# Input projection, attention, chunk products, inverses, read-out and closing norms of a layer in one program

**Trace summary.** How to read it: one execution, slowest core, us unless ns; L and a number is a source line. 1 busy time by engine, 2 the same in 40 slices (tenths; PEclk the granted TensorE clock), 3 DMA queues, 4 the chain that set the end, 5 groups by cost and what they waited for, 6 DMA issues and landing times. The chain is left out here.

```text
span 2899.8 us, 30821 instructions
## 1 busy us (share of the span) xinstructions
PE 2433.2 (84%) x12640; PEld 1695.8 (58%) x12640; DVE 831.5 (29%) x1546; ACT 410.8 (14%) x880; POOL 20.8 (1%) x21
## 2 busy tenths in 40 slices
PE   8988877566666556567999989999999999899998
PEld 5864742111121111115888858788888886687887
DVE  5345632000010001004342445430144333544001
ACT  2123020000000000002001334110010022432000
POOL 0000000000000000000000000000000000100000
PEclk9998979877778888878999999999999999889999
DMA  9711769999999999999873210285388521104430
GB/s 370 298 52 53 293 246 426 428 428 427 429 428 427 428 428 427 427 428 396 313 259 123 93 59 1 84 345 206 140 314 300 215 73 37 59 1 203 147 129 15
DMA packets 74914, 721.71 MB, mean 249 GB/s; under 512 B 8624, under 2 KB 11696, under 8 KB 13232
## 3 DMA queue, kind: packets, MB, share of 16 engines
q1 hardware_dynamic: 74800, 720.09, 61.4%
HBM read 719.01 MB, written 1.05 MB: 248 GB/s over the span
## 5 line engine op out<-in xcount | busy, mean ns | idle before, releaser
L1522 PE MATMUL bank<-pool 128*128 128x256 f32 x2720 | 595.7, 380 | 7.9 <-ACT pool L1449 7.9
L1522 PEld LDWEIGHTS bank<-pool 128*128 128x128 f32 x2720 | 516.1, 191 | 83.5 <-issue 14.0
L1114 PE MATMUL bank<-pool,moe_x_cur 128*32 128x512 f32 x1792 | 264.5, 726 | 141.5 <-DMA pool<-in_w_expert 141.1
L1554 PE MATMUL bank<-trunk_proj,pool 128*128 128x256 f32 x1408 | 306.4, 379 | 0.0
L1554 PEld LDWEIGHTS bank<-trunk_proj,pool 128*128 128x128 f32 x1408 | 266.6, 190 | 36.6 <-issue 0.8
L1114 PEld LDWEIGHTS bank<-pool,moe_x_cur 128*32 128x32 f32 x1792 | 54.4, 121 | 333.8 <-DMA pool<-in_w_expert 227.3
L1130 PE MATMUL bank<-pool,moe_hidT 128*32 128x512 f32 x896 | 153.2, 821 | 76.3 <-DMA pool<-in_w_expert 67.2
L1732 PE MATMUL bank<-pool 128*128 128x256 f32 x672 | 147.5, 379 | 0.0
L1282 DVE TENSOR_TENSOR moe_hid<-bank,moe_silu 128x512 f32<-128x512 f32 x16 | 11.1, 692 | 450.6 <-ACT moe_silu L1238 450.6
L1732 PEld LDWEIGHTS bank<-pool 128*128 128x128 f32 x672 | 127.5, 190 | 19.8 <-issue 2.6
L1130 PEld LDWEIGHTS bank<-pool,moe_hidT 128*32 128x32 f32 x896 | 29.4, 133 | 180.7 <-DMA pool<-in_w_expert 111.5
(11 more groups left out here) (547 smaller groups left out, 2486.0 us busy)
## 6 DMA issues: line engine op xcount, KB each, us to landing
pool<-in_w_expert SPq DMA_DIRECT2D x168, 2048.0 KB, 35.7
pool<-in_w_ff SPq DMA_DIRECT2D x132, 1024.0 KB, 6.9
pool<-in_w_ada SPq DMA_DIRECT2D x66, 1024.0 KB, 6.5
moe_more<-in_w_expert SPq DMA_DIRECT2D x24, 2048.0 KB, 35.9
pool<-in_w_in SPq DMA_DIRECT2D x40, 1024.0 KB, 4.9
pool<-in_w_mod SPq DMA_DIRECT2D x24, 1024.0 KB, 7.2
pool<-in_w_out SPq DMA_DIRECT2D x10, 1024.0 KB, 10.5
pool<-in_small SPq DMA_DIRECT2D x2, 2560.0 KB, 13.2
```

The lines of the kernel that those rows point to most:

```text
L1114: mm = pe.matmul(ps[b][quarter[g], :], x_cur[:, u], w[:, b, g], start=u == 0, stop=u == up_panels - 1)
L1522: mm = pe.matmul(self.ps[p % 3][:, j * T:(j + 1) * T], w[:, j * KD + k], self.hT[:, k], start=k == 0, stop=k == KD - 1)
L1554: mm = pe.matmul(self.ps[3 + q % 2][:, 0:T], w, x[:, k], start=k == 0, stop=k == nk - 1)
```

**Starting point.**

| what | before |
|---|---|
| median of three runs | 2902.6 us (2889.51 to 2904.64) |
| the profiled execution, its span | 2901.57 us, 2899.8 us |
| TensorE matmul, weight load busy | 2433.2 us (84%), 1695.8 us (58%) |
| VectorE, ScalarE, GpSimd busy | 831.5 us, 410.8 us, 20.8 us |
| mean granted TensorE clock | 0.917 |
| TensorE's idle time at the other stage boundaries of the second layer: attention to products, inverses to read-out, read-out to closing norms | 1.60, 2.07, 2.14 us |
| the same in the first layer, with products to inverses and closing norms to output projection | 1.60, 1.81, 2.14; 3.81, 1.25 us |

**Computes.**

```python
z = modulate_2(rms_norm_2(x), shift, scale) @ w_in     # the input projection
# RWKV-7: a scan over tokens, forward and backward, 4 heads of 64
new = state * w_t - (state @ kk_t) * kka_t + v_t * k_t
y = (head_norm(y) * ln_g + ln_b + bonus) * g
# MLA: 8 heads, 64 + 32 query columns, values of 64
p = softmax(scale * (qn @ kn + qp @ kp));  o = p @ v
# retention: 4 heads, forward and backward
scores = (q @ k) * dmat;  y = silu(gate) * (head_norm(scores @ v) * gn_g)
x = x + gate * (concat(rwkv, mla, retention) @ w_out)
```

**Change tried.** The five stages of `mixers` become one class, `Mixers`, whose instructions follow those of `LayerIn` in the same block, for both layers. The semaphores of the five stages are declared in the merged stage and cleared at its end; some are shared (`loaded`) or dropped. The attention loop places the values' product of a head ahead of a turn and one unit later, in the first block too. Inside `Mixers`: the swap for retention's rotation and the first two scores stand beside the last projection pairs; the transposes to token rows stand in attention's last units; the turns of the inverses stand between the products; the last level of the inverses works on quarters of 64x64; decays, bonus, gains and retention's gate stand between the steps of the inverses; retention's norm stands in the read-out, and ScalarE and VectorE share the copies out of it; the final projection parts take the tiles of RWKV, not of retention, last (in `LayerOut`).

```diff
-                for u in range(len(units) + 4):
+                for u in range(len(units) + 5):
                     if u < len(units):
                         scores(u)
+                    if u >= 6 and u % 2 == 0:
+                        mix((u - 6) // 2)
                     if 3 <= u < len(units) + 3:
                         turn(u - 3)
-                    if u >= 5 and u % 2 == 1:
-                        mix((u - 5) // 2)
...
             in_pair(10)
+            beside_last(pe)
             in_pair(11)
...
+        def tensor_beside(pe):
+            pe.wait_ge(enter.in_out, 10)
+            pe.wait_ge(enter.by_sin, 4)
+            for j in range(2):
+                pe.matmul(ps[6 + j], cst["swap_half"], ret_x[:, 2 * j:2 * j + 2], start=True, stop=True).then_inc(swapped, 1)
+            scores(pe, 0)
+            scores(pe, 1)
...
+                if u == n_units:
+                    pe.wait_ge(exped, 13)
+                    turn_tok(1, ps[0])
...
+            def first(n):
...
+                p, q = halves(n % 4)
+                for j in range(4):
+                    if n < steps - 4:
+                        mm = pe.matmul(part(n % 2, j), off[:, n % 4, j], x_inv[:, n % 4, j], start=True, stop=True)
+                    else:
+                        mm = pe.matmul(part(n % 2, j)[q, p], abT[p, n % 4, j, q], x_inv[p, n % 4, j, p], start=True,
+                                       stop=True)
...
+            for g in range(3):
+                products(g)
+            turn_x(0)
+            turn_x(1)
+            products(3)
+            turn_x(2)
+            turn_x(3)
+            for n in range(steps + 1):
+                if n < steps:
+                    first(n)
+                if n >= 1 and n < steps:
+                    second(n - 1)
+                if 2 <= n < steps - 2:
+                    turn_x(n + 2)
+                if n == 4:
+                    pe.wait_ge(multiplied, 2)
+                    pe.wait_ge(masked, n_products)
+                    head_sums(pe, c, ps[7], bonus).then_inc(bonus_summed, 1)
+            early_out(0)
+            tell(0, False)
+            second(steps - 1)
+            ret_score(0)
+            solve(0)
+            tell(1, False)
+            early_out(1)
+            carry(0)
+            ret_score(1)
+            solve(1)
...
+            pe.wait_ge(negated, 4)
+            pe.wait_ge(out_added, 4)
+            read_chunks(0)
+            pe.wait_ge(ret_out, 2)
+            head_sums(pe, c, mean_bank[1], ret_y).then_inc(meaned, 1)
+            read_chunks(1)
+            pe.wait_ge(squared, 1)
+            head_sums(pe, c, sum_bank[1], n_sq[:, 1]).then_inc(summed, 1)
+            read_states(0)
+            read_states(1)
+            out_part(4, range(2, 6), True)
+            pe.wait_ge(y_by_act, 2)
+            pe.wait_ge(y_by_dve, 2)
+            head_sums(pe, c, mean_bank[0], y).then_inc(meaned, 1)
+            for q in range(5, KD):
+                out_part(q, range(2, 6), True)
+            pe.wait_ge(squared, 2)
+            head_sums(pe, c, sum_bank[0], n_sq[:, 0]).then_inc(summed, 1)
+            pe.wait_ge(ret_done, 1)
+            for q in (4, 5, 6, 7, 0, 1, 2, 3):
+                out_part(q, range(6, 8), q < 4)
...
+                ve.tensor_tensor(xt[p, n % 4, :, q], xt[p, n % 4, :, q], quad(4 + n % 2)[p, :, q], SUB)\
+                    .then_inc(updated, 1)
...
+                between(n)
...
         with Stage(nc, "between") as st:
...
+            mixed = mixers(st, 1, enter)
...
                 @block.tensor
                 def _(pe):
                     leave.tensor(pe)
-                    enter.tensor(pe)
+                    enter.tensor(pe, mixed.tensor_beside)
+                    mixed.tensor(pe)
...
-        mixers(nc, c, ps, ring, cs, proj, tables, vec, xT, mod[:, 40:48], mix, dict(b), mark, w_out_slots, w_out_here[SIDE:], I["w_out_2"][1])
```

More of the change, by code:

```diff
@@ L417, in store @@
                     sc.activation(o[1], ps[6 + h % 2][o[0]:o[0] + HEAD, 0:T], ACT.Copy).then_inc(stored, 1)
-                for u in range(len(units) + 5):
+                for u in range(len(units) + 6):
                     if u < len(units):
@@ L428, in _ @@
                         turn_out(u - 3)
-                    if u >= 6 and u % 2 == 0:
-                        store((u - 6) // 2)
+                    if u >= 7 and u % 2 == 1:
+                        store((u - 7) // 2)
 def sine(ve, link, out, x, tmp, quarter):
@@ L1496, in pe_lead_pair @@
         w = self.slots[0].rearrange("p (b n) -> p b n", n=P)
-        pe.wait_ge(self.loaded[0], 16)
+        pe.wait_ge(self.loaded[0], self.before + 16)
         self.pe_lead(pe, w, m, sums, order).then_inc(self.panel_done, 1)
@@ L1513, in pe_pair @@
         w = self.slots[u].rearrange("p (b n) -> p b n", n=P)
-        pe.wait_ge(self.loaded[u], 16 * (p // SLOTS + 1))
+        pe.wait_ge(self.loaded[u], self.before + 16 * (p // SLOTS + 1))
         if p >= 2:
@@ L1535, in panels @@
     def panels(self):
-        return [(self.slots[u], self.loaded[u], 48) for u in range(SLOTS)]
+        return [(self.slots[u], self.loaded[u], self.before + 48) for u in range(SLOTS)]
     def pe_add(self, pe, q, x, nk, n, panels, norm=None, m=0, ready=None):
@@ L1936, in scalar @@
             pair_out(10)
+            beside_last(sc)
             pair_out(11)
@@ L2629, in head_sums @@
     return pe.matmul(bank[:, 0:512], c["ones_head"], x.rearrange("p a b -> p (a b)"), start=True, stop=True)
[L2632 to L2712, removed]
-            def _(pool):
-                for g in range(4):
-                    first = cst[("level_fwd", "level_bwd")[g // 2]][:, 0]
-                    pool.wait_ge(masked, 8 * g + 2)
-                    pool.tensor_tensor(b["xt"][:, g], b["abT"][:, g], first.unsqueeze(1).broadcast_to([P, 4, P]),
-                                       MUL).then_inc(first_off, 1)
-                    pool.wait_ge(first_off, g + 1)
-                    pool.tensor_tensor(b["xt"][:, g], c["ident"].unsqueeze(1).broadcast_to([P, 4, P]),
-                                       b["xt"][:, g], SUB)
@@ L2725, in invert, with out_bank @@
[L2725 to L2735 removed]
+def out_bank(ps, q):
+    return ps[4 + q // 2][:, q % 2 * T:(q % 2 + 1) * T]
@@ new lines, in __init__ @@
+        full, low_rows, high_rows = slice(0, P), slice(0, HEAD), slice(HEAD, P)
+        halves = lambda g: (low_rows, high_rows) if g // 2 == 0 else (high_rows, low_rows)
+        levels = (cst["level_fwd"], cst["level_bwd"])
+        mask = lambda g, n: levels[g // 2][:, n].unsqueeze(1).broadcast_to([P, 4, P])
+        part = lambda i, j: ps[i][:, j * P:(j + 1) * P]
+        quad = lambda i: ps[i].rearrange("p (a b) -> p a b", b=P)
+        order = [(0, 0), (1, 1), (0, 1), (1, 0)]
+        head = lambda half, pair: slice((2 * pair + half) * HEAD, (2 * pair + half + 1) * HEAD)
@@ new lines, in __init__, with sync @@
+        read_bank = lambda n, half: ps[((0, 2), (1, 5))[n][half]]
+        early_bank = lambda q: ps[(6, 5)[q % 2]]
+        mean_bank, sum_bank = (ps[0], ps[4]), (ps[1], ps[3])
+        normed = (y, ret_y)
+        def sync(sp):
+            for j, (slot, done, count) in enumerate(zip(slots, (enter.in_done, enter.shifted, enter.value_made,
+                                                                enter.value_made), (12, 9, NT, NT))):
+                sp.wait_ge(done, count)
+                sp.dma_start(slot, w_out[j]).then_inc(loaded[j], 16)
@@ new lines, in scores @@
+        def scores(pe, u):
+            h, t = units[u]
+            if t == 0 and h % 2 == 0:
+                pe.wait_ge(enter.q_ready, h // 2 + 1)
+            if u >= 4:
+                pe.wait_ge(exped, u - 3)
+            else:
+                pe.wait_ge(*((enter.in_out, 10), (enter.value_out, NT), (enter.in_out, 11), (enter.in_out, 12))[u])
+            pe.matmul(score_bank(u)[:, 0:T], b["q"][:, h, t * P:(t + 1) * P], b["k"][:, h], start=True, stop=True)\
+                .then_inc(scored, 1)
@@ new lines, in exponent, with scalar_beside, scalar, turn_out @@
+        def exponent(sc, u):
+            sc.wait_ge(lowest, u + 1)
+            if u >= 4:
+                sc.wait_ge(turned, u - 3)
+            sc.activation(prob[:, u % 4], score_bank(u)[:, 0:T], ACT.Exp, bias=low[:, u % 4:u % 4 + 1],
+                          accum_out=tot[:, u % 4:u % 4 + 1]).then_inc(exped, 1)
+        def scalar_beside(sc):
+            exponent(sc, 0)
+            exponent(sc, 1)
+        def scalar(sc):
+            def turn_out(u):
+                h, t = units[u]
+                sc.wait_ge(turned, u + 1)
+                if u >= 4:
+                    sc.wait_ge(mixed, h - 1)
+                sc.activation(probT[:, h % 2, :, t * P:(t + 1) * P],
+                              turn_bank(u)[:, 0:T].rearrange("p (j n) -> p j n", n=P), ACT.Copy).then_inc(copied, 1)
+            def store(h):
+                sc.wait_ge(mixed, h + 1)
```

(198 more changed lines are left out.)

614 lines of the change are left out of this document (284 added, 330 removed).

**After the run.** New time over old: 0.9836, so faster.

The changed kernel takes 2853.16 us (median of four runs, 2845.44 to 2853.48), the kernel before 2900.69 us (four runs, 2889.51 to 2904.64): a ratio of 0.9836, 95% interval 0.9803 to 0.9868, or 47.5 us less. The profiled execution of the changed kernel took 2845.44 us, the shortest of its four, with a span of 2843.6 us, so sums over its stages come out some 9 us better than the medians: the spans of the two profiled executions differ by 56.2 us.

The account below looks back on a forecast made before the run. The prediction took TensorE to bound the region. Its terms, 14 + 12 + 6 + 8 - 4 = 36 us saved, gave 2867 us, between 2849 and 2888 us.

Parts of the forecast that it names:

- terms of 14, 18, 8 and -4 us: Both layers: pauses 14 us; attention and chunk products 12 plus inverses 6; read-out 8; clock before the feed-forward -4.
- The pauses, 14 us forecast: Stage boundaries of both layers: one merged stage leaves 6 us saved in the first layer and 8 in the second.
- The price per semaphore: At a stage's end: clearing each semaphore costs an estimated 0.08 us, giving pauses of 10.6 and 11.8 us.
- The clock behind the pauses, 4 us given back in the forecast: Before the feed-forward: the clock falls in the long pause there, 2 us lost per layer.
- Attention, products and inverses, 18 us forecast: Attention and the opening of the chunk products save 6 us per layer, 12 together; the inverses save 6 us.
- the swap and the transposes, 2 us per layer: Opening of the chunk products (3.3 us): swaps and transposes move into holes beside the last projection pairs and attention's tail.
- The quarters: Inverses: four quartered steps of 24 should halve, from two groups of 1.06 us each, saving 3 us per layer.
- The read-out and the norms, 8 us forecast: Read-out at clock 0.81: moving away decays, bonus and part of its norms saves 4 us per layer.
- The way to the other side: Inverses: smaller products hold the clock near 0.81, 10 us per layer, and vector work stalls as much again: 2907 us.

**Why the prediction came out as it did.**

The forecast was 2867 us, 36 us less than before, within 2849 to 2888 us; measured were 2853 us, 47.5 us less. Most of the gain has two causes, and a run put each back alone. TensorE no longer alternates products 64 and 128 rows deep in the read-out: with these interleaved again, and nothing else undone, the changed kernel took 2873.1 us, 20.0 us more. And TensorE no longer stops four times inside each layer: with holes of about the old length, 21.4 us in all, it took 2881.0 us, 27.9 us more. The second isn't all gain, as the pause at the end of a layer grew from 1.25 us to 9.62 and 10.33 us. The order of the products is what the forecast left out, and the main cause of what it missed.

In the two traces the forecast's terms of 14, 18, 8 and -4 us came out as 16.4, 9.9, 33.2 and -4.9 us. So the sum was closer than its terms: the read-out gave four times what was put down for it, and attention, products and inverses about half. That these two misses partly cancel is luck.

**The pauses, 14 us forecast.** The step: six stages end by clearing semaphores one by one, the merged stage clears all of them at once, so only a part of the pauses is saved. The pauses of a layer went from 16.75 to 9.62 us and from 19.64 to 10.33 us, 16.4 us together. The price per semaphore held: the estimate for the new pauses was 10.6 and 11.8 us, and two semaphores more, added in the run with the holes, made them 0.15 and 0.16 us longer. One pause was mostly something else: in the 3.80 us between products and inverses GpSimd still worked for 2.6 us, and 1.40 us of that is left, as TensorE's wait for GpSimd in the merged stage.

**The clock behind the pauses, 4 us given back in the forecast.** Behind the long pause TensorE now starts the rest of the output projection at half speed: the stretch up to the feed-forward grew by 2.9 and 2.1 us, 4.9 us together. The Trainium skill, in TensorE: Matmul & The Clock Gate, section What's actually happening, says that "the default state is throttled, and activity releases the throttle"; the trace agrees, with the first group behind the 10.33 us pause at 2.05 us instead of 1.10 us. What the forecast didn't count is the other side: pauses inside a layer had cost clock too. With TensorE alone held for 2.7 us at each of the four old inner boundaries, the clock stood at 0.55 to 0.62 over the 4 to 6 us behind the holes before the read-out and the norms, and the same records took 3.78 us there instead of 1.99 us. Before the inverses the clock was low ahead of the hole already, and before the products it kept 1.00.

**Attention, products and inverses, 18 us forecast, 9.9 us measured.** From the projection's last pairs to the end of the inverses the layers went from 107.6 to 101.6 us and from 107.1 to 103.2 us. Attention's order alone gave its stage 4.3 and 3.8 us in the kernel before, as forecast. The step that failed is that the swap and the transposes, 2 us per layer, would move into holes of TensorE. Beside the projection there were none: its last two pairs grew from 10.5 to 12.9 us, by the swap and two scores. And the chunk products, now with four masked copies and the inverses' first turns more, grew from 13.9 to 16.5 and 16.9 us: they came to hang on VectorE, busy 15.39 of 16.87 us, and on GpSimd behind it. The quarters gave 2.6 us per layer for 3 forecast (the two groups of 1.06 us per step that the forecast halves would give 4 us; the groups overlap, and follow each other in 0.89 us). The head sum of RWKV's bonus that moved into the inverses took back 0.9 us.

**The read-out and the norms, 8 us forecast, 12.5 and 20.7 us in the two traces.** The step read the stretch's clock of 0.81 and took a gain of 4 us per layer for work moved away; it left out TensorE's own time. That clock was also the second layer's alone, as the first layer's read-out had run at 0.96. An alternating product of the carried state starts 0.36 us behind the last, so the eight of a step take 2.9 us and the reading 11.0 us; grouped, 1.5 and 7.5 us: 6.2 us per layer at the full clock. The Trainium skill, in TensorEngine Tiling (Array Packing), section Key Properties, says that changing the tiling mode, and not just the tile, drains TensorE; the two orders of the same products agree with it. Of the first layer's other 6.3 us, waits of TensorE for VectorE that are gone make 2.2 us (0.52 us twice in the read-out, 1.15 us in the norms), the head sum that moved away 0.9 us, and groups at a low clock behind the two old pauses about 3 us, an estimate from their times there and in the changed kernel. The second layer's further 8.2 us are clock: the kernel before had a fall to 0.50 behind an alternating step in its second layer (read-out 49.0 us) and not in its first (40.9 us), and the run with attention's order alone, which keeps the old read-out, had it in neither; so not every execution of the old order has them, and how often it does no run shows. The run with the products interleaved again had such a fall in both layers, which is the other 8 us of its 20.

**The way to the other side.** The fear was that smaller products hold the clock down in the inverses and that the vector work between their steps stalls them. TensorE was busy in all of the 49.73 and 50.92 us, at a clock of 1.00 and 0.97. What the second layer lost stood in its first group, 3.20 us instead of 1.95 us, far ahead of the quarters: 64-row products among themselves didn't hurt the clock.

What stays open is why the same interleaved order loses the clock in some executions and layers and not in others, and why some holes cost clock and others don't.

**What to carry to other kernels.**

Where products of different depth alternate, compare the start-to-start times of the records with those of a group of one shape, and set one shape together: here that was worth 12 us of TensorE's own time, and with the clock up to 20 us, without a product less. Before merging stages, count what their ends cost; a pause whose length grows with its semaphores is in good part moved, not removed (20.0 of 36.4 us were left here), so place it where the work behind it suffers least from a fallen clock. And an engine that is busy throughout has no holes to move work into: only a shorter instruction stream, or another order of it, helps there.

**What the runs showed of the hardware.**

- A change between products 128 and 64 rows deep costs TensorE about 0.25 us here, an estimate from 11.0 - 7.5 us over 14 changes saved in the reading, and 2.9 - 1.5 us over six in a step. It may hold a second effect: grouped, eight records 64 rows deep took 0.50 us to the next group's start where eight 128 rows deep with as many columns took 0.89 us, so products 64 rows deep also gain from standing among themselves. No run separates the two.
- The granted clock fell to 0.50 while the trace showed TensorE busy for 6.00 of 6.00 us, behind a step of eight alternating products. The Trainium skill, in TensorE: Matmul & The Clock Gate, section A second HAM failure mode: psum-queue depth-cycling, describes a clock that goes to and fro because TensorE idles very briefly between groups of matmuls; a busy time whose ends are modelled would not show such idling, and the trace can't tell more.
- The length of a hole alone doesn't tell its cost in clock. A hole of 2.73 us before the chunk products left the clock at 1.00, one of 2.66 us before the read-out brought it to 0.55 over the next 6 us; and behind the same pause of 1.60 us before the products, one group took 1.95 us in one execution and 3.60 us in another.
- Clearing a semaphore at the end of a stage lengthens the pause by 0.06 to 0.08 us, an estimate from 1.25 us with 10 of them, 6.14 us with 69, 9.62 us with 124 and 10.33 us with 134. Two more made 9.77 and 10.49 us of the last two.
